# Block norms from sums over four tokens a partition, their roots and the gated product on GpSimd

## The diff under test

The x norms of blocks 0 to 15, the kv norms and the q norms (all but the two halo tokens) are summed in another layout: the squares are the stationary operand, 128 tokens at a time with a stride of four, and the moving operand is one column that holds 1/d. The sums of 512 tokens then stand in four columns over 128 partitions. VectorE adds the epsilon, GpSimd raises to the power -0.5, SyncE's queue writes the 512 roots to memory and reads them back broadcast to all partitions. TensorE makes the sums between units 3 and 4 of block i+2; ScalarE squares x ahead of the exponentials; the product of gated input and root goes from VectorE to GpSimd, behind the casts.

```diff
@@ -136,6 +136,7 @@
     w_dn = din("w_down", [DFF, D])
     roots_d = nc.dram_tensor("roots", [40, 512], F32, kind="Internal").ap()
     ab_d = nc.dram_tensor("ab", [3 * NB + 2 * (-(-(CH + 1) // 512)), 2, 128, 4, 512], F32, kind="Internal").ap()
+    rows_d = nc.dram_tensor("rows", [5 * NB, 2, 512], F32, kind="Internal").ap()
     hf_d = nc.dram_tensor("hf", [4, 128, CH + 1], F32, kind="Internal").ap()
     out_d = nc.dram_tensor("out", [D, CH], F32, kind="ExternalOutput").ap()
 
@@ -193,6 +194,8 @@
         ONESB = bf(128)
         ONESF = f32(128)
         LP = f32(192)
+        NRT = [LP[:, 104 + 8 * i:112 + 8 * i] for i in range(2)]
+        SHARE = LP[:, 120:122].bitcast(BF16)
         lam_o, flg_o, ba_o, bi_o = (PPL[n][0] for n in ("lam", "flg", "ba", "bi"))
         fwo, fbo = PPL["fw"][0], PPL["fb"][0]
         CAR = f32(64)
...
@@ -469,12 +473,41 @@
             if 0 <= i + 3 < K1 or i + 3 == KB - 1:
                 yield "ss", i + 3
 
+        def by_rows(i):
+
+            return [u for u in norms(i) if i >= 0 and u[1] < KB - 1]
+
+        def by_act(i):
+            return [u for u in norms(i) if u not in by_rows(i)]
+
         A_ITERS = range(-5, NL + 1)
-        nrm_no = {}
+        nrm_key = []
         for i in A_ITERS:
-            for u in norms(i):
-                nrm_no[u] = len(nrm_no)
-        nrm_key = {v: k for k, v in nrm_no.items()}
+            if by_rows(i):
+                nrm_key.append(("rows", i))
+            nrm_key += by_act(i)
+        nrm_no = {u: b for b, u in enumerate(nrm_key)}
+        by_row_of = {u: i for i in A_ITERS for u in by_rows(i)}
+
+        def row_cols(i):
+            whats = [u[0] for u in by_rows(i)]
+            return slice(0 if "ss" in whats else 4, 4 if whats == ["ss"] else 8)
+
+        def norm_in(e, *u):
+            if u in by_row_of:
+                i = by_row_of[u]
+                e.wait_ge(row_in.s, row_in.at(i, by_rows(i)[0][0]))
+            else:
+                e.wait_ge(nrm_rb.s, nrm_rb.at(*u))
+
+        def norm_bank_free(e, u):
+            b = nrm_no[u] - 2
+            if b >= 0:
+                last = nrm_key[b]
+                if last[0] == "rows":
+                    e.wait_ge(row_e.s, row_e.at(last[1]))
+                else:
+                    e.wait_ge(nrm_ln.s, nrm_ln.at(*last))
         a_tiles = []
 
 
@@ -757,10 +790,26 @@
                     sp.dma_start(out=STGY3, in_=w_in[:, 512:1280].rearrange("(k p) c -> p k c", p=128)).then_inc(wy_in.s, wy_in.tick16("w"))
             for w in range(NL):
                 n = wins[w][3]
+                if by_rows(w):
+                    c = row_cols(w)
+                    sp.wait_ge(row_r.s, row_r.at(w))
+                    sp.dma_start(out=rows_d[w, c.start // 4:c.stop // 4, :].rearrange("g (p j) -> p g j", p=128),
+                                 in_=NRT[w % 2][:, c].rearrange("p (g j) -> p g j", j=4)).then_inc(row_st.s, row_st.tick16(w))
                 sp.wait_ge(g_s.s, g_s.at(w, "sq"))
                 if w:
                     sp.wait_ge(a_st.s, a_st.at(w - 1))
                 sp.dma_start(out=ab_d[w, 0, :, :, 0:n], in_=ta(w)[:, :, 0:n]).then_inc(a_st.s, a_st.tick16(w))
+                for what, k in by_rows(w)[::-1]:
+                    _, s, t0, n_ = blk(k)
+                    sp.wait_ge(row_st.s, row_st.at(w))
+                    if what == "ss":
+                        sp.wait_ge(pj_out.s, pj_out.at(k - 2, 5))
+                        out = rstd_of(k)
+                    else:
+                        sp.wait_ge(*((ckvn.s, ckvn.at(k - 1)) if k <= K1 else (cqn.s, cqn.at(k - 1, 1))))
+                        out = KRB
+                    sp.dma_start(out=out, in_=rows_d[w, 0 if what == "ss" else 1, :].partition_broadcast(128)).then_inc(
+                        row_in.s, row_in.tick16(w, what))
                 sp.wait_ge(g_b.s, g_b.at(w))
                 if w:
                     sp.wait_ge(b_st.s, b_st.at(w - 1))
@@ -863,6 +912,8 @@
             pool.memset(NEGH, -0.5)
             pool.memset(POSH, 0.5)
             pool.memset(ONESB, 1.0)
+            for c, d in enumerate((D, 128, 256)):
+                pool.memset(SHARE[:, c:c + 1], 1.0 / d)
             pool.memset(ONESF, 1.0).then_inc(consts.s, consts.tick("all"))
             pool.iota(IDF, [[1, 128]], base=0, channel_multiplier=-1, allow_small_or_imprecise_dtypes=True).then_inc(ident.s, ident.tick("f"))
             pool_stage_a(pool)
@@ -1017,6 +1068,11 @@
                             pool.wait_ge(g_i.s, g_i.at(i, ct))
                         pool.tensor_scalar(out=XC3[:, ct, 0:n], in0=tap_src(w, ct, 3), scalar1=PP[:, cwo + ct * 4 + 3:cwo + ct * 4 + 4],
                                            scalar2=ppc("cb", 4 * kw + ct), op0=ALU.mult, op1=ALU.add).then_inc(tap0.s, tap0.tick(w, ct))
+                    if by_rows(i):
+                        c = row_cols(i)
+                        pool.wait_ge(row_e.s, row_e.at(i))
+                        pool.tensor_tensor(out=NRT[i % 2][:, c], in0=NRT[i % 2][:, c], in1=NEGH[:, 0:1].to_broadcast([128, c.stop - c.start]),
+                                           op=ALU.pow).then_inc(row_r.s, row_r.tick(i))
                     for ct in range(4):
                         if w >= 1:
                             pool.wait_ge(g_mm.s, g_mm.at(w - 1, ct, 1))
@@ -1027,6 +1083,12 @@
 
                 if not 0 <= w < NL:
                     x_block(i + 4)
+                if 0 <= i < NL:
+                    n = wins[i][3]
+                    pool.wait_ge(g_i.s, g_i.at(i, 3))
+                    pool.wait_ge(g_s.s, g_s.at(i))
+                    pool.tensor_tensor(out=ti(i)[:, :, 0:n], in0=ti(i)[:, :, 0:n], in1=A23[:, :, 0:n], op=ALU.mult).then_inc(g_b.s, g_b.tick(i))
+                    pool.wait_ge(g_b.s, g_b.at(i))
                 if i == -4:
                     for s in range(2):
                         gates_in(s)
@@ -1092,13 +1154,29 @@
                 if 0 <= i < NL:
                     gates(i, (2, 3))
                 if 0 <= i + 2 < KB:
-                    proj(i + 2, range(2, 6))
-                for u in norms(i):
-                    what, k = u
-                    b = nrm_no[u]
-                    if b >= 2:
-                        pe.wait_ge(nrm_ln.s, nrm_ln.at(*nrm_key[b - 2]))
-                    bank = ps[2 + b % 2]
+                    proj(i + 2, range(2, 4))
+                if by_rows(i):
+                    norm_bank_free(pe, ("rows", i))
+                    bank = ps[2 + nrm_no["rows", i] % 2]
+                    for what, k in by_rows(i):
+                        if what == "ss":
+                            pe.wait_ge(xsq.s, xsq.at(k))
+                            parts, c = [XSQ3[:, kc, :] for kc in range(8)], 0
+                        elif what == "kv":
+                            pe.wait_ge(kvsq.s, kvsq.at(k))
+                            parts, c = [CKSQ[:, 0:512]], 1
+                        else:
+                            pe.wait_ge(kvsq.s, kvsq.at(k, 1))
+                            parts, c = [CKSQ[:, 0:512], CKSQ[:, 512:1024]], 2
+                        for j in range(4):
+                            o = j + (0 if what == "ss" else 4)
+                            for q, part in enumerate(parts):
+                                ins = pe.matmul(bank[:, o:o + 1], lhsT=part.rearrange("p (t j) -> p j t", j=4)[:, j, :], rhs=SHARE[:, c:c + 1],
+                                                start=(q == 0), stop=(q == len(parts) - 1))
+                        ins.then_inc(nrm_mm.s, nrm_mm.tick(what, k))
+                for what, k in by_act(i):
+                    norm_bank_free(pe, (what, k))
+                    bank = ps[2 + nrm_no[what, k] % 2]
                     if what == "kv":
                         pe.wait_ge(kvsq.s, kvsq.at(k))
                         ins = pe.matmul(bank, lhsT=ONESB[:, 0:128], rhs=CKSQ[:, 0:512], start=True, stop=True)
...
@@ -1529,6 +1609,8 @@
                             g_t.s, g_t.tick(i, ct, 1))
                 gate_branch(i + 2, (0, 1))
 
+                if i > -3:
+                    squares(i + 3)
                 if 0 <= i < NL:
                     for ct in range(4):
                         act.wait_ge(g_t.s, g_t.at(i, ct, 0))
@@ -1541,9 +1623,7 @@
                     act.wait_ge(g_s.s, g_s.at(i, "sq"))
                     act.activation(out=A23[:, :, 0:n], in_=A23[:, :, 0:n], func=AF.Sqrt, scale=-0.25, bias=c_quarter).then_inc(
                         g_s.s, g_s.tick(i))
-                if i > -3:
-                    squares(i + 3)
-                for u in norms(i):
+                for u in by_act(i):
                     what, k = u
                     bank = ps[2 + nrm_no[u] % 2]
                     act.wait_ge(nrm_mm.s, nrm_mm.at(*u))
@@ -1857,12 +1937,12 @@
                 if 0 <= i < K1:
                     _, s, t0, n = blk(i)
                     key0 = s * CH + t0
-                    dve.wait_ge(nrm_rb.s, nrm_rb.at("kv", i))
```

(23 more changed lines are left out.)

## What the kernel has to compute

```python
def rms_norm(x, g):
    return x * rsqrt(mean(x * x, axis=-1) + EPS) * g

h = rms_norm(x, attn_norm)
proj = h @ w_in            # [x-branch 512 | gate branch 512 | q-latent 256 | kv-latent 128 | rope key 32]
c_q  = rms_norm(proj[..., OFF_CQ:OFF_CKV], q_a_norm)
c_kv = rms_norm(proj[..., OFF_CKV:OFF_KR], kv_a_norm)

def rg_lru(x, w_a, b_a, w_i, b_i, lam, reverse):      # x: the x-branch after a width-4 depthwise conv
    r = sigmoid(block_diag(x, w_a) + b_a)
    i = sigmoid(block_diag(x, w_i) + b_i)
    log_a = -LRU_C * r * softplus(-lam)
    a = exp(log_a)
    b = sqrt(-expm1(2.0 * log_a)) * (i * x)
    h[t] = a[t] * h[t-1] + b[t]                       # forward and reverse directions
```

## The kernel as it stood

| what | before |
|---|---|
| median of 3 runs | 2427.26 us (2426.72 to 2429.3) |
| profiled execution | 2407.69 us |
| its span | 2406.0 us |
| PE, DVE, ACT, POOL busy, whole span | 81%, 70%, 76%, 23% |
| 260 to 360 us: PE, DVE, ACT, POOL busy | 69.0, 84.3, 87.9, 46.8 us |
| 260 to 360 us: granted TensorE clock | 0.81 |
| 460 to 560 us: PE, DVE, ACT, POOL busy | 49.5, 82.6, 97.3, 46.5 us |
| ScalarE: Ln (L1564), Exp (L1566) of a norm, mean | 662 ns, 607 ns |
| VectorE: product of gated input and root (L1953), mean | 2361 ns |
| GpSimd: 128x2048 product in the attention (L891) | 3870 ns |
| GpSimd: root of four columns (L879), mean | 1223 ns |

### Profiler output for the unedited kernel

The page is one execution under the profiler, slowest core; times in us unless marked ns, Lnnn a source line. Parts: engine busy times, 40 slices in busy tenths (PEclk is TensorE's granted clock), DMA queues, the critical chain, the costliest instruction groups (busy, mean ns, idle before and its releaser), DMA issues.

```text
span 2406.0 us, 52171 instructions; the slowest of 8 cores (2396.0 to 2406.0 us)
## 1 busy us (share of the span) xinstructions
PE 1950.2 (81%) x16917; PEld 1085.9 (45%) x16917; DVE 1694.1 (70%) x3338; ACT 1826.9 (76%) x2197; POOL 557.8 (23%) x530
## 2 busy tenths in 40 slices
PE   3667766752698888989899888898887699999997
PEld 1222222311355555555555555565443245555554
DVE  2797888887776766757575868611456499889986
ACT  3698889996699889999999999998456464444440
POOL 3444544443222211212121222200101010001100
PEclk9888888865699999999999999999999899999999
DMA  7445555626032322223233222160103043324406
GB/s 154 88 127 117 138 127 120 141 98 147 15 91 53 79 82 56 68 53 89 68 82 73 53 51 65 42 135 1 57 1 36 1 48 42 44 27 49 49 1 140
DMA packets 158468, 174.99 MB, mean 73 GB/s; under 512 B 64960, under 2 KB 131008, under 8 KB 156672
## 3 DMA queue, kind: packets, MB, share of 16 engines
q1 hardware_dynamic: 75152, 124.98, 18.5%
q0 software_dynamic: 83056, 46.67, 15.4%
HBM read 163.69 MB, written 54.61 MB: 91 GB/s over the span
## 4 chain that ended last, share of the span: by engine, by line
PE 34%; ACT 32%; DVE 15%; issue 12%; DMA 4%; POOL 2%; ACTq 1%; DVEq 1%; SPq 0%; POOLq 0%
ACT arena L1634 23%; PE psum L1444 9%; PE psum L1458 6%; PE psum L1223 4%; PE psum L1073 3%; DMA arena<-w_in 2%; DMA arena<-xt 2%; PE psum L1236 2%; DVE arena L2330 2%; ACT arena L1503 1%; DVE arena L1852 1%; PE psum L1395 1%; PE psum L1115 1%; PE psum L1375 1%; ACT arena L1535 1%
## 5 line engine op out<-in xcount | busy, mean ns | idle before, releaser
L1634 ACT ACTIVATE arena<-psum 128x1024 bf16<-128x1024 f32 x1024 | 988.4, 1023 | 52.7 <-PE psum L1223 47.6
L1223 PE MATMUL psum<-arena 96*128 96x512 bf16 x2048 | 615.3, 381 | 83.4 <-ACT arena L1634 57.1
L1236 PEld LDWEIGHTS psum<-arena 128*128 128x128 bf16 x8192 | 386.6, 98 | 251.8 <-issue 18.7
L1236 PE MATMUL psum<-arena 128*128 128x65 bf16 x8192 | 416.3, 193 | 4.3 <-DVE arena L2136 2.9
L1444 PE MATMUL psum<-arena 128*128 128x412 bf16 (+1 forms) x1760 | 323.9, 337 | 5.4 <-DVE arena L2330 2.4
L1742 ACT ACTIVATE arena<-psum,arena 128x410 f32<-128x410 f32 (+1 forms) x220 | 150.3, 692 | 230.8 <-PE psum L1444 197.4
L2330 DVE SCALAR_TENSOR_TENSOR arena<-psum,arena 128x410 f32<-128x410 f32 (+1 forms) x440 | 273.6, 642 | 27.3 <-ACT arena L1742 4.4
L879 POOL TENSOR_TENSOR arena<-arena 128x4 f32<-128x4 f32 x128 | 156.5, 1223 | 569.2 <-DVE arena L2090 569.2
L1073 PE MATMUL psum<-arena 128*128 128x512 bf16 (+1 forms) x1008 | 248.5, 406 | 30.7 <-DVE arena L1823 25.8
L1444 PEld LDWEIGHTS psum<-arena 128*128 128x128 bf16 x1760 | 169.3, 97 | 146.4 <-issue 14.0
L1223 PEld LDWEIGHTS psum<-arena 96*128 96x128 bf16 x2048 | 137.5, 97 | 166.9 <-issue 143.9
(11 more groups left out here) (252 smaller groups left out, 2740.3 us busy)
## 6 DMA issues: line engine op xcount, KB each, us to landing
ab<-arena SPq DMA_DIRECT2D x24, 1024.0 KB, 5.7
arena<-ab SPq DMA_DIRECT2D x48, 512.0 KB, 6.6
arena<-xt POOLq DMA_DIRECT2D x20, 1024.0 KB, 12.8
ab<-arena SPq DMA_DIRECT2D x16, 820.0 KB, 5.2
arena<-ab SPq DMA_DIRECT2D x32, 410.0 KB, 5.7
arena<-w_up POOLq DMA_DIRECT2D x44, 256.0 KB, 5.4
arena<-roots SPq DMA_DIRECT2D x35, 205.0 KB, 4.8
arena<-xt SPq DMA_DIRECT2D x4, 1640.0 KB, 9.8
```

The lines of the kernel that those rows point to most:

```text
L1223: ins = pe.matmul(ps[2 * (i % 2) + half], lhsT=kt[0:96, t * 128:(t + 1) * 128], rhs=qt[0:96, q0 + 512 * half:q0 + 512 * (half + 1)], start ...
L1236: ins = pe.matmul(acc3(j // 4)[:, j % 4, 0:65], lhsT=PT[i % 4][:, 128 * j:128 * j + 128], rhs=vv3[:, t, 0:65], start=(t == 0 and j % 4 == ...
L1634: act.activation(out=PT[i % 4], in_=psum[:, b:b + 1024], func=AF.Exp).then_inc(ex.s, ex.tick(i))
```

## A guess before measuring

It took a ring of x load, squares, sums, taps and next x load as the bound, 29.5 us against 25.19 a block. +56 us and -10 us gave +46, about 2473; it predicted 2470 us, range 2410 to 2520.

## Measured

Change in run time: +2.7%.

The changed kernel took 2487.15 us (median of 4 runs, 2463.83 to 2499.41) against 2427.26 us; the ratio on record is 1.0273, interval 1.0233 to 1.0314 (the two medians alone, 59.9 us apart, give 1.0247). Executions in which one die ran visibly slower at a lower granted clock are left out of every median here. The profiled execution took 2487.07 us.

What follows compares the result with a forecast made beforehand.

Steps and rivals of the forecast that it cites:

- one term of the wrong sign: Blocks of the gate branch, which need no squares: four lose table load, Ln and Exp, 4 x 2.5 = -10 us.
- the lighter ScalarE: ScalarE loses Ln, Exp and a 1.28 us table load; four gate-branch blocks were to gain 2.5 us each.
- the x ring: Blocks with squares and gates: x load, squares, sums, projection unit, taps, next x load; 30.5 us, taken as 29.5, against 25.19.
- 12.6 us for the load: In the round from x load to x load: the load lands 12.6 us after its issue.
- 3.6 for the squares: In the same round: ScalarE's squares of the landed x take 3.6 us.
- 3 for the one-column sums: In the same round: 32 one-column products with a 124 ns weight load each, up to 4.0 us, taken as 3.
- 2.0 for a projection unit: In the same round: one projection unit, now behind the sums, takes 2.0 us.
- 9.3 for the way through the taps: In the same round: 9.3 us from the projection unit's eviction to the next x load's issue.
- thirteen blocks at +4.3 us: Blocks with both squares and gates: each was to lose 4.3 us, +56 us in all.
- The root's way through memory fits inside the longer period: Roots written to memory and read back: the trip was to fit inside the longer block period; no time was added.
- GpSimd has room for it: The 2048-column product of gated input and root, taken off VectorE: GpSimd was said to have room; no cost was given.
- The other side named: x loads land in about 8 us, the ring falls to 25 us: 32 us gained, 2395 us; faster was given 0.19.

## Looking back

### Why the prediction was right, with one term of the wrong sign

**The outcome.** Slower, 2470 us in 2410 to 2520, was forecast; 2487.15 us was measured (ratio 1.0273).

**The main cause: the sums of squares now stand in two rings, where before they stood beside them.** A window is the up to 512 tokens whose gates one iteration makes, and "windows 0 to 10" is the time from the last input-gate tanh of window 0 to that of window 10. VectorE must read the sums in the middle of its convolution taps; the taps release the casts, the x load is issued behind the third cast, and the next sums need that load squared. In the changed kernel such a round took 28.3 us on average, from squares to squares, against 25.5 before, and the squares waited 84.9 us for x between 60 and 620 us (22.2 before). The second ring runs over the roots: sums, GpSimd's root, store, broadcast, eviction of the first units, further projection, next sums. Giving x a third buffer brought 291.2 us for windows 0 to 10 down to 283.0 only; letting nobody wait for the roots, 297.1; both together 257.7, where the kernel before has 257.1. The two rings together hold back 33.5 us of this stretch, as much as it lost (34.1), and they are nearly of one length: cut either one alone and the other holds.

**Two more things nearly cancel, and the prediction had only one of them.** With both rings cut, the seven windows without rope angles took 157.1 us against 178.6 before: 3 us a window, as the lighter ScalarE was to bring where no ring holds. The three windows in which VectorE builds the angles of the rotary position code took 100.5 against 78.2. There ScalarE takes the sine of the angles ahead of its next tanh. Before, squares and roots filled the time (the sine waited 1.5 us in the stage); in the changed kernel it waited 35.8 us in three waits. With the product alone moved to GpSimd it waited 14.6 us, and one angle instruction took 4.8 us in place of 0.64. In the changed kernel itself the three windows took 113.5 us and the seven 177.9, against 78.2 and 178.6. So the rings ate the gain in most windows, and the net loss shows where the angles are built. That the sine's wait is what costs there is read from the traces; no run moved it.

**The size of the x ring was right in one round and too large in most, and the total came out near by luck.** The forecast took 12.6 us for the load, 3.6 for the squares, 3 for the one-column sums, 2.0 for a projection unit and 9.3 for the way through the taps, 30.5 us in all, and went on with 29.5. Measured in one round: 11.3, 3.8, then 1.4 from the start of the sums to VectorE's read of them, 3.4 to the eviction of the unit, and 9.3, in all 29.1. The 32 one-column products took 1.2 us, not 3 to 4: 32 weight loads of 117 ns each overlap. That step of the sum read a mean duration as a pace. The unit cost more because TensorE ran at the lower of its clock levels: granted 0.52 while the unit ran, 1.00 in the 4 us behind it (columns after the length: busy time of PE, PEld, DVE, ACT and POOL, granted clock, DMA share, GB/s). Its eight matmuls came 0.43 us apart, 3.4 us in all; those at the full clock came 0.21 apart. TensorE had waited 5.2 us ahead of 307.4 and ran at 0.57 from there to 313.0.

```profile
315.50:319.00 3.50, 3.50 (x16) 1.30 (x14) 0.18 (x2) 3.35 (x4) 1.66 (x1) 0.52 0.04 1
319.00:323.00 4.00, 3.84 (x18) 1.58 (x17) 3.55 (x6) 3.91 (x4) 0.61 (x1) 1.00 0.67 154
```

That round is one of those behind the rope angles. Plain rounds took 26.0 to 27.0 us from squares to squares (23.4 to 26.4 before), those behind the angles 28.1 to 29.2, those with the angles 31.3 to 32.7, and in the last the squares waited for no x at all. The forecast of thirteen blocks at +4.3 us, +56 in all, stands against +42.6: +7.4 ahead of window 0, +34.1 in windows 0 to 10 and +1.1 in windows 10 to 13. It had priced every block alike and left the angles out; windows 10 to 13 contain no angles and lost almost nothing.

**The step that failed: "The root's way through memory fits inside the longer period", and -10 us in the blocks of the gate branch.** There the x ring doesn't exist, so there is no longer period for the trip to hide in. Four of these blocks were forecast to gain 2.5 us each from the lighter ScalarE; windows 13 to 21 lost 16.2 us instead. One round of the changed kernel, timeline from 518 to 546 us:

```profile
518.56 0.75 DVE L1941 SCALAR_TENSOR_TENSOR arena<-arena 128x512 bf16<-128x512 f32 x1 [9.49 <-DMA arena<-rows]
...
527.43 0.16 DVE L2003 TENSOR_SCALAR arena<-psum 128x4 f32<-128x4 f32 x1
527.74 1.03 POOL L1074 TENSOR_TENSOR arena<-arena 128x4 f32<-128x4 f32 x1 [2.84 <-DVE arena L2003]
528.84 0.32 SPq L796 DMA_DIRECT2D rows<-arena  x1
529.31 0.53 SPq L801 DMA_DIRECT2D ab<-arena  x1
531.83 0.32 SPq L811 DMA_DIRECT2D arena<-rows  x1
...
541.45 1.42 DVE L1947 SCALAR_TENSOR_TENSOR arena<-arena 128x512 bf16<-128x512 f32 x2 [7.50 <-DMA arena<-rows]
```

From VectorE's read of the sums to the landed roots are 14 us: root 1.0, store 3.0 until the broadcast is issued, broadcast 9.5, issued behind an 820 KB store on the same queue; a round takes 22.9 us against 19.9 us a block before. With that store issued behind the broadcasts windows 13 to 21 fell from 160.7 to 151.2 us, and with nobody waiting for the roots to 146.3 (144.5 before). The Trainium skill (DMA: Bandwidth & Descriptors, "Queues, rings and completion order") says that each DMA engine consumes the descriptors of a queue in ring order. The trace is in line with it: behind the store this broadcast took 9.5 us to land. Between 460 and 600 us the median of the broadcasts was 9.8 us in the changed kernel and 4.4 with the broadcasts issued ahead of the store.

**"GpSimd has room for it."** By busy time yes, but the prediction left out that a product on GpSimd holds VectorE. With the product moved alone the kernel took 2431.12 us against 2414.07 for the kernel before measured beside it (ratio 1.0058), and windows 0 to 10 took 12.2 us more, 11.2 of them in the three with rope angles. In the whole change moving it back gains nothing: with the product on VectorE again the kernel took 2490.05 us, ratio 1.0317.

**The other side named.** The ring was to vanish if x loads landed in about 8 us. They landed in 10.4 (12.6 before), so they did speed up, but not enough.

### What to carry to other kernels

When a result is read earlier in an in-order engine's stream, or a producer is pulled forward, walk the new dependency all the way round to the same instruction of the next iteration, DMA issue and landing included, and compare that with the period; engine busy time says nothing about it. A small round trip through memory is priced with whatever stands ahead of it on its queue, and every stretch with a period of its own needs its own check. Look at every iteration's length before pricing one and multiplying: an iteration with extra work in it (here the rope angles) can carry most of a loss. An engine made lighter may only reach a wait sooner that its old work had hidden. When cutting one ring gains little, cut it together with the next one before calling it harmless.

### What had not been expected of the hardware

- VectorE instructions stretch while GpSimd's 4 us product runs. An fp32 tensor_scalar of 128x512 took 639 ns before and 4786 ns with the product alone on GpSimd; the kv normalising (1073 ns before) took 2125 ns in the changed kernel; four input gates took 7.54 us in one block with both rings cut, in place of 2.49 in one of the changed kernel. It also goes for instructions with two inputs in SBUF. The Trainium skill (SBUF — State Buffer, "SBUF: two separate sides") calls the port pair of VectorE and GpSimd an exclusive lock that is held for a whole instruction, for VectorE's 2-port modes and for two SBUF inputs against a reading GpSimd; these rows agree with it.
- One-column matmuls with a fresh 128x128 weight load each, stride four in the stationary operand: 32 in 1.20 us, 38 ns apiece, though the profile gives each weight load a mean of 117 ns.
- The granted TensorE clock between 100 and 400 us was 0.71 in the changed kernel, against 0.83 at 90 to 370 us before and 0.81 with both rings cut. PE was busy 182.81 of 300 us and 195.73 of 280. It fell where TensorE waited more. At the lower level a projection unit of eight matmuls took 3.4 us; matmuls at the full clock came 0.21 us apart, 1.7 us for eight. What this adds to the stage as a whole was not separated.
- The cores drift apart: spans of 2445.3 to 2485.5 us after against 2396.0 to 2406.0 before. Windows 13 to 21, which wait on the broadcasts, took 152.8 to 174.8 us by core, and 144.5 on every core before.
